# Making the gated linear attention inputs on VectorE, over the eight v steps, instead of on GpSimd

**Trace summary.** How to read it: one execution, slowest core, us unless ns; L and a number is a source line. 1 busy time by engine, 2 the same in 40 slices (tenths; PEclk the granted TensorE clock), 3 DMA queues, 4 the chain that set the end, 5 groups by cost and what they waited for, 6 DMA issues and landing times.

```text
span 1016.8 us, 17447 instructions
## 1 busy us (share of the span) xinstructions
PE 989.7 (97%) x6682; PEld 974.6 (96%) x6682; DVE 537.3 (53%) x648; ACT 412.3 (41%) x507; POOL 168.6 (17%) x142
## 2 busy tenths in 40 slices
PE   4998999999999999999999999999999999979998
PEld 2998999999999999999999999999999999979998
DVE  7467634324666457754444544444445444695442
ACT  5355224443334344444344443444433332453331
POOL 4303601101115254100000000000002333340000
PEclk9999999999999999999999999999999999999999
DMA  7343442436664334544444444444447444336541
GB/s 275 125 156 114 165 144 87 143 124 210 218 213 158 125 110 139 166 145 150 157 147 144 147 154 153 144 144 152 153 150 261 146 151 156 104 103 204 172 165 39
DMA packets 52532, 155.45 MB, mean 153 GB/s; under 512 B 6192, under 2 KB 17136, under 8 KB 52496
## 3 DMA queue, kind: packets, MB, share of 16 engines
q1 hardware_dynamic: 39456, 140.19, 41.5%
q10 hardware_dynamic: 13040, 14.75, 4.3%
HBM read 147.32 MB, written 7.60 MB: 152 GB/s over the span
## 4 chain that ended last, share of the span: by engine, by line
PE 94%; DVE 4%; DMA 1%; issue 0%; ACT 0%; SPq 0%; DVEq 0%; ACTq 0%
PE bank L1062 29%; PE bank L1063 29%; PE bank L1064 29%; DVE mo L884 1%; DVE x_lo L633 1%; DVE w_lo L608 1%; DMA x_sb<-in_x_t 1%; PE bank L1216 1%; PE bank L1207 1%; PE bank L1127 1%; PE bank L1278 0%; DVE m_lo L898 0%; PE bank L1217 0%; PE bank L1196 0%; PE bank L1167 0%
## 5 line engine op out<-in xcount | busy, mean ns | idle before, releaser
L608 DVE TENSOR_TENSOR w_lo<-w_raw,w_hi 128x1024 fp32r<-128x1024 f32 x256 | 333.6, 1307 | 398.0 <-ACT w_hi L334 231.1
L1062 PE MATMUL bank<-x_hi,w_hi 128*128 128x320 f32 x1280 | 399.2, 312 | 3.0 <-DVE v_b L705 2.7
L1063 PE MATMUL bank<-x_lo,w_hi 128*128 128x320 f32 x1280 | 396.9, 310 | 0.0
L1064 PE MATMUL bank<-x_hi,w_lo 128*128 128x320 f32 x1280 | 396.9, 310 | 0.0
L334 ACT ACTIVATE w_hi<-w_raw 128x1024 fp32r<-128x1024 f32 x156 | 163.9, 1058 | 292.0 <-PE bank L1064 289.5
L1062 PEld LDWEIGHTS bank<-x_hi,w_hi 128*128 128x128 f32 x1280 | 241.6, 189 | 4.8 <-DVE w_lo L608 2.9
L1063 PEld LDWEIGHTS bank<-x_lo,w_hi 128*128 128x128 f32 x1280 | 241.7, 189 | 0.1
L1064 PEld LDWEIGHTS bank<-x_hi,w_lo 128*128 128x128 f32 x1280 | 241.5, 189 | 0.0
L1062 PE MATMUL bank<-m_hi,w_hi 128*128 128x320 f32 x480 | 148.3, 309 | 0.0
L1063 PE MATMUL bank<-m_lo,w_hi 128*128 128x320 f32 x480 | 148.3, 309 | 0.0
L1064 PE MATMUL bank<-m_hi,w_lo 128*128 128x320 f32 x480 | 148.3, 309 | 0.0
(11 more groups left out here) (226 smaller groups left out, 941.1 us busy)
## 6 DMA issues: line engine op xcount, KB each, us to landing
w_raw<-in_w_units SPq DMA_DIRECT2D x260, 512.0 KB, 3.3
state_dec<-in_s ACTq DMA_DIRECT2D x8, 512.0 KB, 6.4
out_st_dec<-state_dec ACTq DMA_DIRECT2D x8, 512.0 KB, 4.5
x_sb<-in_x_t SPq DMA_DIRECT2D x8, 320.0 KB, 6.9
h<-in_x_t ACTq DMA_DIRECT2D x4, 640.0 KB, 6.4
out_y<-pe_out ACTq DMA_DIRECT2D x16, 160.0 KB, 2.5
out_st_prompt<-state ACTq DMA_DIRECT2D x1, 512.0 KB, 3.0
consts<-in_consts SPq DMA_DIRECT2D x1, 416.0 KB, 8.9
```

The lines of the kernel that those rows point to most:

```text
L608: dve.tensor_tensor(wlo[:, q], raw[:, q], whi[:, q].bitcast(F32), ALU.subtract).then_inc(lo_ready, 1)
L1062: pe.matmul(acc, h, hi[:, k0 + k, :], start=first and k == 0, stop=False)
L1063: pe.matmul(acc, h, lo[:, k0 + k, :], start=False, stop=False)
L1064: m = pe.matmul(acc, l, hi[:, k0 + k, :], start=False, stop=last and k == UK - 1)
```

**Old kernel.**

| | before |
|---|---|
| median of 3 runs | 1017.82 us (1017.72 to 1022.45) |
| span of the profiled execution | 1016.8 us |
| TensorE (PE) busy | 989.7 us (97%) |
| VectorE (DVE) busy | 537.3 us (53%) |
| ScalarE (ACT) busy | 412.3 us (41%) |
| GpSimd (POOL) busy | 168.6 us (17%) |
| chain that ended last | TensorE 94%, VectorE 4%, DMA 1% |

**Task.**

```python
u_a, v_a, z_a, q_b, k_b, v_b, z_b, a_lr, m_a, m_b = split_cols(xn @ w_in)
log_a = jax.nn.log_sigmoid((a_lr @ w_a2 + b_a).astype(jnp.float32)) / GATE_TAU
def step(S, inp):                       # one block of positions, b: decay summed within it
    b = jnp.cumsum(ab.astype(jnp.float32), axis=-2)
    q_t = qb * jnp.exp(b)
    k_t = kb * jnp.exp(-b)
    att = jnp.where(mask, jnp.einsum('bhtd,bhsd->bhts', q_t, k_t), 0.0)
    o = jnp.einsum('bhts,bhsv->bhtv', att, vb) + jnp.einsum('bhtd,bhdv->bhtv', q_t, S)
    b_last = b[..., -1:, :]
    k_d = kb * jnp.exp(b_last - b)
    S = jnp.exp(b_last[..., 0, :])[..., None] * S + jnp.einsum('bhsd,bhsv->bhdv', k_d, vb)
    return S, o
```

**Change tried.** The four products and the fourteen decayed copies and products are issued by VectorE instead of GpSimd. The loop over the v steps is written out, and behind each v step's own work stands one piece: the four products behind v steps 0 to 3, the copies for 64-wide blocks behind 4, those for 128-wide blocks behind 5 and 6, those for the prompt's state behind 7. Where one piece reads another, VectorE waits for its own semaphore. TensorE waits for the last four instructions instead of GpSimd's last one.

```diff
--- before.py
+++ after.py
@@ -244,7 +244,7 @@
         logits_done = sem("logits_done")
         absneg_ready, softplus_ready = sem("absneg_ready"), sem("softplus_ready")
         spans_ready, exps_ready = sem("spans_ready"), sem("exps_ready")
-        decays_kept, gla_in = sem("decays_kept"), sem("gla_in")
+        gla_in = sem("gla_in")
         att_zeroed, att_done, att_masked = sem("att_zeroed"), sem("att_done"), sem("att_masked")
         att_copied = sem("att_copied")
         kdt_done, kdt_copied = sem("kdt_done"), sem("kdt_copied")
@@ -695,14 +695,54 @@
             ends_d = q_dec[:, :, SEQ:T].rearrange("p h (c t) -> p h c t", t=DEC_L)[:, :, :, DEC_L - 1]
             then(dve.tensor_copy(decays[:, :, 0:NBLK], ends))
             then(dve.tensor_tensor(decays[:, :, D64:D64 + 4], decays[:, :, 0:NBLK:2], decays[:, :, 1:NBLK:2], ALU.mult))
-            dve.tensor_tensor(decays[:, :, D128:D128 + 1], decays[:, :, D64 + 2:D64 + 3],
-                              decays[:, :, D64 + 3:D64 + 4], ALU.mult).then_inc(decays_kept, 1)
-            dve.tensor_copy(decays[:, :, DDEC:DDEC + DEC_B], ends_d).then_inc(decays_kept, 1)
-            with repeat(dve, KE // 2, {acc_t: 2}) as i:
-                for b in range(2):
-                    split_lo(S_V + b, i)
-                    sums(S_V + b, i)
-                    acc_t.up(dve.tensor_tensor(v_sb[:, 2 * i + b, :], bank[b][:, 0:T], r, ALU.mult))
+            then(dve.tensor_tensor(decays[:, :, D128:D128 + 1], decays[:, :, D64 + 2:D64 + 3],
+                                   decays[:, :, D64 + 3:D64 + 4], ALU.mult))
+            own.up(dve.tensor_copy(decays[:, :, DDEC:DDEC + DEC_B], ends_d))
+
+            blk_k = k_dec[:, :, 0:SEQ].rearrange("p h (c t) -> p h c t", t=BLK)
+            blk_q = q_dec[:, :, 0:SEQ].rearrange("p h (c t) -> p h c t", t=BLK)
+
+            def decayed(out, x, d0, d1=None, step=1, positions=BLK):
+
+                if d0 is None:
+                    return dve.tensor_copy(out, x)
+                n = 1 if d1 is None else len(range(d0, d1, step))
+                by = decays[:, :, d0:(d0 + 1 if d1 is None else d1):step]
+                if n == 1:
+                    return dve.tensor_tensor(out, x, by.to_broadcast([P, HB, positions]), ALU.mult)
+                by = by.rearrange("p h (c o) -> p h c o", o=1).to_broadcast([P, HB, n, positions])
+                return dve.tensor_tensor(out, x, by, ALU.mult)
+
+            def gla_inputs(t):
+
+                if t < 4:
+                    x, y = ((k_dec, k_sb), (q_dec, q_sb), (k_mid, k_sb), (q_mid, q_sb))[t]
+                    dve.wait_ge(dve_own, own.value)
+                    then(dve.tensor_tensor(x[:], x[:], y[:], ALU.mult))
+                elif t == 4:
+                    own.up(decayed(q_64[:, :, :, 0:BLK], blk_q[:, :, 2::4, :], None))
+                    own.up(decayed(q_64[:, :, :, BLK:2 * BLK], blk_q[:, :, 3::4, :], 2, NBLK, 4))
+                    own.up(decayed(k_64[:, :, :, 0:BLK], blk_k[:, :, 0::4, :], 1, NBLK, 4))
+                    then(decayed(k_64[:, :, :, BLK:2 * BLK], blk_k[:, :, 1::4, :], None))
+                elif t == 5:
+                    own.up(decayed(q_128[:, :, 0:BLK], blk_q[:, :, 4, :], None))
+                    own.up(decayed(q_128[:, :, BLK:2 * BLK], blk_q[:, :, 5, :], 4))
+                    then(decayed(q_128[:, :, 2 * BLK:P], q_64[:, :, 1, :], D64 + 2, positions=64))
+                elif t == 6:
+                    own.up(decayed(k_128[:, :, 0:2 * BLK], k_64[:, :, 0, :], D64 + 1, positions=64))
+                    own.up(decayed(k_128[:, :, 2 * BLK:3 * BLK], blk_k[:, :, 2, :], 3))
+                    then(decayed(k_128[:, :, 3 * BLK:P], blk_k[:, :, 3, :], None))
+                else:
+                    decayed(k_256[:, :, 0:P], k_128[:], D128, positions=P).then_inc(gla_in, 1)
+                    decayed(k_256[:, :, P:P + 64], k_64[:, :, 1, :], D64 + 3, positions=64).then_inc(gla_in, 1)
+                    decayed(k_256[:, :, P + 64:P + 96], blk_k[:, :, 6, :], 7).then_inc(gla_in, 1)
+                    dve.tensor_copy(k_256[:, :, P + 96:SEQ], blk_k[:, :, 7, :]).then_inc(gla_in, 1)
+
+            for t, s in enumerate(range(S_V, S_ZB)):
+                split_lo(s)
+                sums(s)
+                acc_t.up(dve.tensor_tensor(v_sb[:, t, :], bank[s % 2][:, 0:T], r, ALU.mult))
+                gla_inputs(t)
 
             def gate_input(s, n):
 
@@ -945,42 +985,6 @@
             for w, n in ((wst, CHUNK), (wsb, DEC)):
                 pool.affine_select(out=w[:], in_=w[:], compare_op=ALU.is_ge, fill=0.0, base=0,
                                    pattern=[[0, HA], [1, n]], channel_multiplier=-1).then_inc(ws_masked, 1)
-
-            pool.wait_ge(acc_read, S_V)
-            pool.wait_ge(decays_kept, 2)
-            for x, y in ((k_dec, k_sb), (q_dec, q_sb), (k_mid, k_sb), (q_mid, q_sb)):
-                pool.tensor_tensor(x[:], x[:], y[:], ALU.mult).then_inc(gla_in, 1)
-
-
-            blk_k = k_dec[:, :, 0:SEQ].rearrange("p h (c t) -> p h c t", t=BLK)
-            blk_q = q_dec[:, :, 0:SEQ].rearrange("p h (c t) -> p h c t", t=BLK)
-
-            def decayed(out, x, d0, d1=None, step=1, positions=BLK):
-
-                if d0 is None:
-                    return pool.tensor_copy(out, x)
-                n = 1 if d1 is None else len(range(d0, d1, step))
-                by = decays[:, :, d0:(d0 + 1 if d1 is None else d1):step]
-                if n == 1:
-                    return pool.tensor_tensor(out, x, by.to_broadcast([P, HB, positions]), ALU.mult)
-                by = by.rearrange("p h (c o) -> p h c o", o=1).to_broadcast([P, HB, n, positions])
-                return pool.tensor_tensor(out, x, by, ALU.mult)
-
-            pool.wait_ge(gla_in, 4)
-            then(decayed(q_64[:, :, :, 0:BLK], blk_q[:, :, 2::4, :], None))
-            then(decayed(q_64[:, :, :, BLK:2 * BLK], blk_q[:, :, 3::4, :], 2, NBLK, 4))
-            then(decayed(k_64[:, :, :, 0:BLK], blk_k[:, :, 0::4, :], 1, NBLK, 4))
-            then(decayed(k_64[:, :, :, BLK:2 * BLK], blk_k[:, :, 1::4, :], None))
-            then(decayed(q_128[:, :, 0:BLK], blk_q[:, :, 4, :], None))
-            then(decayed(q_128[:, :, BLK:2 * BLK], blk_q[:, :, 5, :], 4))
-            then(decayed(q_128[:, :, 2 * BLK:P], q_64[:, :, 1, :], D64 + 2, positions=64))
-            then(decayed(k_128[:, :, 0:2 * BLK], k_64[:, :, 0, :], D64 + 1, positions=64))
-            then(decayed(k_128[:, :, 2 * BLK:3 * BLK], blk_k[:, :, 2, :], 3))
-            then(decayed(k_128[:, :, 3 * BLK:P], blk_k[:, :, 3, :], None))
-            then(decayed(k_256[:, :, 0:P], k_128[:], D128, positions=P))
-            then(decayed(k_256[:, :, P:P + 64], k_64[:, :, 1, :], D64 + 3, positions=64))
-            then(decayed(k_256[:, :, P + 64:P + 96], blk_k[:, :, 6, :], 7))
-            pool.tensor_copy(k_256[:, :, P + 96:SEQ], blk_k[:, :, 7, :]).then_inc(gla_in, 1)
 
             def add_squares(x, first, last):
 
@@ -1152,7 +1156,7 @@
                 step(s, xhi, xlo)
                 if t == 0:
 
-                    pe.wait_ge(gla_in, 5)
+                    pe.wait_ge(gla_in, 4)
                     for c in range(2):
                         for h in range(HB):
                             pe.matmul(bank[4 + c][:, P * h:P * h + P], k_mid[:, h, P * c:P * c + P],
```

**Effect.** About level: a run takes 0.28% less time than it did.

| | before | after |
|---|---|---|
| median of 20 executions | 1020.36 us (1017.01 to 1022.45) | 1016.89 us (1012.45 to 1018.26) |
| ratio after / before, 95% interval | | 0.9972 (0.9961 to 0.9982) |
| profiled execution, its span | 1016.8 us | 1016.5 us |
| GpSimd busy | 168.6 us | 142.2 us |
| VectorE busy | 537.3 us | 536.5 us |

The change makes the kernel faster by 0.28% (2.9 us of 1020); the means of the twenty lie 2.96 us apart, the medians 3.47. Executions of either kernel fall into two groups some 4 us apart, so a median says little without the lowest and highest time beside it. The two profiled executions differ by only 0.3 us, and that is the first thing to explain.

The account below looks back on a forecast made before the run. The prediction took TensorE to bound the kernel, fed in the v steps by VectorE's low parts and bank reads. Removing idle time and lower clock gave 1017.8 - 4.4 = 1013.4 us, range 1012.3 to 1015.8.

Parts of the forecast that it names:

- VectorE and GpSimd hold each other up: In the v steps, while GpSimd multiplies k and q, two VectorE subtractions take 7.75 us; one alone takes 1.23.
- TensorE therefore idles 2.5 us in the v steps: VectorE comes late, so TensorE idles the whole stretch from 98.90 to 101.40 us; the change should remove this.
- runs on at half its clock for a while: After idling in the v steps, TensorE's granted clock is 0.50, the 1.2 GHz level; this should go too.
- 4.46 us: Price of idle time and lower clock, seen on ScalarE in the v steps: 6.92 us idle once, 2.46 as a rule.
- The added work on VectorE: Products and pieces moved to VectorE behind the v steps: nothing added lies on TensorE's path.
- 1.5 us a product: Estimate for one product on VectorE in the v steps: 1.22 x 1280 / 1024 = 1.5 us.
- room for one piece a step: Behind each later v step VectorE has 2.3 us free every 3.5; the pieces need some 1.5 us a step.
- the sum 1017.8 - 4.4: Whole kernel: the v steps' idle time and lower clock both go, giving 1013.4 us, just short of half a per cent.
- the stated range: Whole kernel's time after the change: from 1012.3 to 1015.8 us.
- another fall only as the companion of a new wait of TensorE: Way to slower: a low part delayed in one more step, TensorE idles, clock falls; another 4.4 us, 1022.2 us; slower 0.04.

**Why the prediction was wrong in its size and right in its mechanism.**

**What the change does, 4.45 us.** The prediction said that VectorE and GpSimd hold each other up, that TensorE therefore idles 2.5 us in the v steps and runs on at half its clock for a while, and that 4.46 us go with that. This was right to 0.01 us in the profile: from the last q read to the first z read the kernel took 67.81 us before and 63.36 after. Two runs show the cause by itself. With eighteen GpSimd instructions of the old sizes put back into the changed kernel, on data that nobody reads, VectorE's low parts took 3.2 us instead of 1.23, TensorE idled 2.3 us again, and the time was 0.9997 (0.9984 to 1.0009) of the kernel before. With the work left on GpSimd but dealt out over the v steps, TensorE didn't idle and the ratio was 0.9973 (0.9958 to 0.9987), the same as the change's 0.9972. So the gain comes from not having GpSimd do all of this work in one go beside VectorE; which engine does it is second. (That VectorE's backlog behind the exponentials is needed for the harm was not tested by itself.) One part of the gain was not brought back by a run: in the profile with the load put back the clock stayed at 1.00 behind the idle time, and the same stretch took 65.92 us, so the idle time came back there (2.56 us) and the other 1.9 us of the 4.45, which the lower clock cost, did not.

**How the two hold each other up.** A low part that starts beside a GpSimd product of 2.98 us ends 1.08 us after the product does, and takes 1.23 us when alone; the read of a bank, which has one operand in PSUM, took 0.48 us in both kernels, beside GpSimd's work or not. The Trainium skill (SBUF — State Buffer, section "SBUF: two separate sides") says that a VectorE instruction with two inputs in SBUF and a GpSimd instruction that reads SBUF exclude each other for the whole instruction, whichever starts first. The trace agrees: 3.93 us for a GpSimd product with a low part waiting beside it, about 2.98 + 1.

**The added work on VectorE.** The prediction estimated 1.5 us a product and room for one piece a step. Measured were 1.48 us, and no later low part made TensorE wait in the v steps. Right.

**The step that failed: the sum 1017.8 - 4.4.** The time that it starts from was too low, and not all of the saving arrives.

- *What it was taken from.* 1017.8 us was the median of three executions, two of them in the lower of two groups. Over twenty the kernel before has a median of 1020.36 us, 2.5 us more. The full 4.46 us taken off that would be 1015.9 us, already just outside the stated range.
- *What arrives.* The prediction let the whole saving of the v steps arrive at the end, with TensorE's clock everywhere else as it was; it thought of another fall only as the companion of a new wait of TensorE, and none came. Measured were 3.47 us between the medians and 2.96 between the means. The lowest times lie 4.56 us apart (1012.45 against 1017.01), about what the v steps give. But on the mean the changed kernel stands 4.24 us above its lowest time and the kernel before 2.64 above its own, and these 1.6 us are what doesn't arrive. They are the executions with more time at the lower clock.

The profiles show where such time is lost, though they compare the changed kernel's longest execution with one of the lower group before: 1.18 + 0.33 us in and behind the attention's products, where the granted clock was 0.50, the 1.2 GHz level, from 155.9 to 159.1 us, and 1.97 us where TensorE waits for the parts of h, at 0.50 between 901 and 907. Another 0.74 us is a later start, whose cause is not known. That a stretch with the same instructions and no wait can fall to the lower level, in some executions more than in others, was not in the sum.

**Why the clock fell more often.** Over all executions the lowest times are 1012.45 us against 1016.85, which is 4.4 apart. But 38 of 78 executions of the kernel before lie within 2.3 us of its lowest and only 5 of 32 of the changed kernel. The mean clock of the executions says the same: 0.995 or less in 28 of these 32, and in 16 of the 35 of the kernel before on one chip. Why is not settled. That the old idle time spared the later stretches is unlikely: with 30 unread products ahead of the v steps, 4.4 us more work and still no idle time there, the kernel took 1.0006 (0.999 to 1.0023) of the time before, with 4 of 12 executions in the upper group (1021.88 us and more) and 7 within 2.3 us of the lowest time before. With 15, 2.2 us more, the median was 1017.83 us and no execution took more than 1018.37, so less than half of the added time arrived. (Both ran on another chip, where the changed kernel was not timed.) What these runs change is when the later stretches come. In eight profiles the attention's products fell to the lower clock when they began between 151.2 and 153.5 us after the start, and not at 149.3, 149.6, 153.85 or 154.9; in these profiles the change moved them from 154.9 to 151.2.

**What stays open.** The position is supported, not proved: no profile of the kernel before in its upper group was taken, and in the profiles of one and the same work the start itself differs by up to 2 us (last q read at 85.90 to 87.98 us). The three latest starts, 87.61 us and more, all have the falls and the three earliest, up to 86.20, have none, so what makes a start late may bring the falls as well; the two between them (86.42 with a fall, 87.12 without) don't fit this. The Trainium skill (TensorE: Matmul & The Clock Gate, section "Part 1: The HAM clock gate (the 'warmup' mystery)") says that the chip's watch over TensorE's activity runs freely and doesn't begin anew with a kernel. The band of positions seen here could then be chance, or come from the distances between one stretch and another; no run here decides it. The time near the end was not won back by keeping TensorE busy in its waits for h: ratio 0.9974 (0.9956 to 0.9991), as without.

**What to carry to other kernels.**

When one VectorE instruction takes three times as long as its kind in a stretch (3.9 us for 1.23 here), look at what GpSimd does in that stretch; dealing GpSimd's work out into VectorE's gaps was worth as much as moving it. Price a removed wait with the lower clock behind it, but don't expect all of it at the end: other stretches can lose their clock in more of the executions afterwards, which cost 1.6 us of 4.5 on the mean here. And before subtracting from a median, look whether the executions fall into groups: a median of three lay 2.5 us under that of twenty.

**What the runs showed of the hardware that was not expected.**

- An idle time of 2.3 us of TensorE in the v steps, with the load put back on GpSimd, brought no fall of its granted clock behind it (1.00 from 105 to 111 us); 2.5 us in the kernel before brought one to 0.50. The attention's products, in which TensorE was busy all of the time, brought one in four of eight profiles; from the first z read until behind these products (up to the last norm's reciprocal) those took 1.5 to 3.0 us longer than the kernel before.
- Executions of one kernel fell into groups some 4 us apart, and on one chip their mean granted clock told the groups apart (0.997 against 0.993 to 0.995 in 35 executions of the kernel before).
- Work put ahead of the v steps arrived only in part: 2.20 us more on TensorE raised the median from 1016.89 and 1017.46 (two sets of executions of the changed kernel) to 1017.83, and 4.39 us more to 1018.39, though on another chip, where the lowest time of the kernel before was 1016.92 us against 1016.85.
